# Twenty-two expert-weight slots laid under the front's tensors, with four buffers for the front's split weights

**Profile.** One profiled execution on the slowest core, in us unless ns is written; L12 is line 12 of the kernel. 1 busy time (PEld: TensorE's weight loads), 2 busy tenths in 40 slices (PEclk: granted clock), 3 DMA queues, 4 the chain that ended last, 5 costly groups with the idle time before them and its releaser, 6 DMA issues.

```text
span 446.9 us, 7296 instructions
## 1 busy us (share of the span) xinstructions
PE 381.7 (85%) x2826; PEld 264.7 (59%) x2826; DVE 200.9 (45%) x382; ACT 150.4 (34%) x244; POOL 18.9 (4%) x46
## 2 busy tenths in 40 slices
PE   2999999999999999999949797978797968669681
PEld 2999999798898898898744251525242424114110
DVE  0956386887878673964561132221212222102213
ACT  5842343555655454432311211213131313013004
POOL 1000002100000000000110052000000000000001
PEclk9999999999999999999969999999999999969957
DMA  8993865264356445689797999999999999999942
GB/s 307 415 417 136 367 245 229 95 235 127 118 186 250 131 178 169 230 324 382 292 408 294 420 422 419 416 420 419 420 421 422 418 418 422 421 420 422 419 204 94
DMA packets 21334, 140.26 MB, mean 314 GB/s; under 512 B 2624, under 2 KB 3008, under 8 KB 5312
## 3 DMA queue, kind: packets, MB, share of 16 engines
q1 hardware_dynamic: 20304, 138.34, 77.5%
q10 hardware_dynamic: 1008, 1.62, 1.0%
HBM read 138.90 MB, written 1.05 MB: 313 GB/s over the span
## 4 chain that ended last, share of the span: by engine, by line
PE 71%; DMA 8%; SPq 7%; DVE 6%; ACT 4%; issue 3%; DVEq 0%; POOLq 0%; POOL 0%
PE bank L1163 11%; PE bank L1164 10%; PE bank L1165 10%; PE bank L1499 10%; SPq L495 7%; DMA ring<-in_experts 6%; PE bank L1522 6%; PE bank L1531 6%; PE bank L1472 6%; PE bank L1278 2%; PE bank L1405 2%; PE bank L1407 2%; PE bank L1406 2%; ACT gab L754 2%; DMA ring<-in_front 2%
## 5 line engine op out<-in xcount | busy, mean ns | idle before, releaser
L1163 PE MATMUL bank<-xhi,part 128*128 128x256 f32 x320 | 92.8, 290 | 0.2 <-DVE xlo L792 0.2
L1164 PE MATMUL bank<-xlo,part 128*128 128x256 f32 x320 | 90.5, 283 | 0.0
L1165 PE MATMUL bank<-xhi,part 128*128 128x256 f32 x320 | 90.4, 283 | 0.0
L1499 PE MATMUL bank<-ring,kv 128*32 128x512 f32 x512 | 59.5, 596 | 13.0 <-DMA ring<-in_experts 6.6
L420 DVE TENSOR_TENSOR part<-ring,part 128x2048 fp32r<-128x2048 f32 (+1 forms) x28 | 61.6, 2218 | 7.8 <-ACT part L413 7.8
L1163 PEld LDWEIGHTS bank<-xhi,part 128*128 128x128 f32 x320 | 61.2, 191 | 6.2 <-issue 6.1
L1164 PEld LDWEIGHTS bank<-xlo,part 128*128 128x128 f32 x320 | 61.2, 191 | 0.0
L1165 PEld LDWEIGHTS bank<-xhi,part 128*128 128x128 f32 x320 | 61.2, 191 | 0.0
L413 ACT CAST part<-ring 128x2048 fp32r<-128x2048 f32 (+1 forms) x28 | 51.5, 1850 | 20.0 <-DMA ring<-in_front 20.0
L1115 DVE TENSOR_TENSOR h<-h,bank 128x512 f32<-128x512 f32 x32 | 22.0, 688 | 76.9 <-PE bank L1531 76.9
L1531 PE MATMUL bank<-gab,vbd 128*128 128x512 f32 x64 | 35.3, 677 | 12.5 <-ACT gab L754 12.5
(11 more groups left out here) (235 smaller groups left out, 489.5 us busy)
## 6 DMA issues: line engine op xcount, KB each, us to landing
ring<-in_experts SPq DMA_DIRECT2D x92, 1024.0 KB, 17.6
ring<-in_front SPq DMA_DIRECT2D x30, 1024.0 KB, 7.1
ring<-in_projs SPq DMA_DIRECT2D x4, 512.0 KB, 4.7
ring<-in_front SPq DMA_DIRECT2D x2, 560.0 KB, 17.3
h<-in_x SPq DMA_DIRECT2D x2, 512.0 KB, 3.8
oT<-in_vecs ACTq DMA_DIRECT2D x2, 512.0 KB, 7.8
squares<-in_experts SPq DMA_DIRECT2D x1, 1024.0 KB, 7.1
merged<-in_experts SPq DMA_DIRECT2D x1, 1024.0 KB, 15.2
```

The lines of the kernel that those rows point to most:

```text
L1163: mm(dst, whi, ahi, start=start, stop=False)
L1164: mm(dst, whi, alo, start=False, stop=False)
L1165: return mm(dst, wlo, ahi, start=False, stop=stop)
L1499: ins = mm(bank[0][CAP * e:CAP * (e + 1)], xgT[:, q, CAP * e:CAP * (e + 1)], expert(j, q, e), start=(q == 0), stop=(q == NQ1 - 1))
```

**Starting point.**

- median of 3 runs: 448.46 us (445.97 to 449.43)
- span of the profiled execution: 446.9 us
- TensorE busy: 381.7 us (85%)
- VectorE busy: 200.9 us (45%)
- ScalarE busy: 150.4 us (34%)
- GpSimd busy: 18.9 us (4%)
- moved by DMA: 140.26 MB, mean 314 GB/s

**Reference program.**

```python
def reference(x, ...):                       # x: 1 x 256 x 1024, float32
    h = x
    xn = rms_norm(h, norm1_g)
    proj = xn @ w_in                         # 1024 -> q, kv, gates, pool, conv, merge gates
    q, kv, nsa_g, pool_u, conv_h, conv_b, conv_c, merge_g = jnp.split(proj, split_at, axis=-1)
    y_nsa = nsa_mixer(q, kv, nsa_g, ...) @ w_nsa_proj
    y_pool = pool_mixer(pool_u, ...) @ w_pool_proj
    y_conv = short_conv_mixer(conv_h, conv_b, conv_c, conv_w) @ w_conv_proj
    mg = sigmoid(merge_g).reshape(B, T, 3, D)
    merged = mg[:, :, 0] * y_nsa + mg[:, :, 1] * y_pool + mg[:, :, 2] * y_conv
    h = h + merged @ w_o
    h = h + hier_moe(rms_norm(h, norm2_g), ...)   # 32 experts, 1024 -> 256 -> 1024, top 2 of one group
    return rms_norm(h, final_norm_g)
```

**Patch.** The ring gets 22 slots. Six of them lie under tensors that only the front uses (`xhi`, `xlo`, `merged`, `oT`, `mixed`, the projections), expert chunks go straight there, and the parked copies with GpSimd's work go away. The front's split weights have two sets in place of three, used in turn. Each group of 48 chunks (four blocks) goes over the slots in the order of `AT`, where slots 0 to 3 come three times, slots 4 to 21 twice. SyncE's order of issue is written out.

```diff
-SLOTS = 16
+SLOTS = 22
...
-SLOT_PROJ = 3
-SET_C, SET_B, SET_A = 4, 8, 12
-CHUNK_SET = {CH_Q: SET_A, CH_KV: SET_B, CH_VG: SET_C, CH_UH: SET_A, CH_BC: SET_C,
-             CH_M0A: SET_B, CH_M0B: SET_C, CH_NSA: SET_A, CH_WO: SET_B, CH_WO + 1: SET_A}
-for _i in range(N_MG):
-    CHUNK_SET[CH_MG + _i] = (SET_B, SET_A)[_i % 2]
+SLOT_CMP = 0
+SLOT_FREE = 4
+SLOT_PROJ, SLOT_PROJHI, SLOT_MIX = 7, 8, 9
+SET_A, SET_B = 10, 14
+SLOT_XLO, SLOT_MERGED, SLOT_O, SLOT_XHI = 18, 19, 20, 21
+
+AT = [*range(SLOTS), *range(13), *range(4), *range(13, SLOTS)]
+CHUNK_SET = {n: (SET_A, SET_B)[i % 2] for i, n in enumerate(SPLITS)}
...
+NC = ROUND * NQ
+HELD = {s: [c for c in range(NC) if AT[c] == s] for s in range(SLOTS)}
+def turn(c):
+    return HELD[AT[c]].index(c)
+def earlier(c):
+    return HELD[AT[c]][turn(c) - 1] - (NC if turn(c) == 0 else 0)
...
-            for n in range(N_CHUNKS):
...
+            def early(first, end):
                 for c in range(first, end):
                     sp.dma_start(ring[:, c], experts[c // NQ, c % NQ]).then_inc(expert_in[c], 16)
...
+            front_chunk(CH_UH, 0)
+            front_chunk(CH_CV, 0)
+            front_chunk(CH_CV, 1)
+            front_chunk(CH_UH, 1)
+            projections(0)
+            projections(1)
+            early(SLOT_FREE, SLOT_PROJ)
+            front_chunk(CH_BC, 0)
+            front_chunk(CH_BC, 1)
+            sp.wait_ge(hidp_full, 2)
+            early(0, 2)
+            front_chunk(CH_MG, 0)
+            front_chunk(CH_MG, 1)
+            sp.wait_ge(hidp_full, 4)
+            early(2, SLOT_FREE)
...
+            front_chunk(CH_M0A, 0)
+            front_chunk(CH_M0A, 1)
+            front_chunk(CH_M0B, 0)
+            front_chunk(CH_M0B, 1)
+
+            sp.wait_ge(yc_full, N_MG)
+            early(SLOT_PROJ, SET_A)
+            front_chunk(CH_NSA, 0)
+            front_chunk(CH_NSA, 1)
+            front_chunk(CH_WO, 0)
+            front_chunk(CH_WO, 1)
+            early(SLOT_XLO, SLOT_MERGED)
+            front_chunk(CH_WO + 1, 0)
+            front_chunk(CH_WO + 1, 1)
+
+            sp.wait_ge(wo_used, 1)
+            early(SET_A, SET_A + 2)
+            sp.wait_ge(wo_used, 2)
+            early(SET_A + 2, SET_B)
+            sp.wait_ge(wo_full, 4)
+            early(SET_B, SLOT_XLO)
+            early(SLOT_MERGED, SLOT_O)
+            sp.wait_ge(xn2_done, NT)
+            early(SLOT_O, SLOT_XHI)
+            sp.wait_ge(lgT_full, 1)
+            early(SLOT_XHI, SLOTS)
+
+            for c in range(SLOTS, NC):
+                sp.wait_ge(expert_used, earlier(c) + 1)
+                sp.dma_start(ring[:, AT[c]], experts[c // NQ, c % NQ]).then_inc(expert_in[AT[c]], 16)
...
-            for n, pieces in enumerate(spare):
...
-                    nc.gpsimd.tensor_copy(ring[:, c % SLOTS, i * w:(i + 1) * w], piece[:, at:at + w]).then_inc(expert_in[c % SLOTS], 4)
...
-                return ring[:, (j * NQ + q) % SLOTS, e * 512:(e + 1) * 512]
+                return ring[:, AT[j * NQ + q], e * 512:(e + 1) * 512]
```

More of the change, by code:

```diff
@@ L121, in build @@
         stat = sb("stat", [P, 64])
[L124 to L128, removed]
+        part = {s: over(f"part{s}", [P, SLOT], "ring", s * SLOT) for s in range(SET_A, SET_B + 4)}
+        xhi = over("xhi", [P, KT, T], "ring", SLOT_XHI * SLOT)
+        xlo = over("xlo", [P, KT, T], "ring", SLOT_XLO * SLOT)
+        merged = over("merged", [P, KT, T], "ring", SLOT_MERGED * SLOT)
         qT = sb("qT", [P, REP, T])
@@ L146, in build @@
         otmp = sb("otmp", [P, KVG * NT * HD])
-        oT = sb("oT", [P, REP, T])
+        oT = over("oT", [P, REP, T], "ring", SLOT_O * SLOT)
         gab = sb("gab", [P, 2, 512])
         wg = sb("wg", [P, 2, P])
-        mixed = sb("mixed", [P, 2, 2, T])
+        mixed = over("mixed", [P, 2, 2, T], "ring", SLOT_MIX * SLOT)
         rw = sb("rw", [P, KT, HD])
@@ L170, in build @@
         scT = att[:, 0:512]
-        mixhi = over("mixhi", [P, 1024], "ring", (SET_C + 3) * SLOT)
-        mixlo = over("mixlo", [P, 1024], "mixed")
-        projhi = over("projhi", [P, 2, PROJ], "ring", (SET_C + 1) * SLOT)
+        mixhi = over("mixhi", [P, 1024], "ring", SLOT_MIX * SLOT + 1024)
+        mixlo = over("mixlo", [P, 1024], "ring", SLOT_MIX * SLOT)
+        projhi = over("projhi", [P, 2, PROJ], "ring", SLOT_PROJHI * SLOT)
         projlo = over("projlo", [P, 2, PROJ], "ring", SLOT_PROJ * SLOT)
@@ L189, in build @@
         convh = gb.rearrange("p (a t) -> p a t", a=2)
[L190 to L195, removed]
+        pc = att[:, 512:1024].rearrange("p (a c) -> p a c", c=32)
+        pcT = att[:, 1024:1536].rearrange("p (a q) -> p a q", q=P)
+        mhi = (xhi[:, 0:4], xhi[:, 4:8])
+        mlo = over("mlo", [P, KT, T], "ring", SLOT_MERGED * SLOT)
         qflat = qT[:].rearrange("p r t -> p (r t)")
@@ L209, in build @@
         yN = gab[:].rearrange("p a c -> p (a c)")
-        h2T = over("h2T", [P, KT, T], "xhi")
-        squares = over("squares", [P, KT * T], "xlo")
+        h2T = over("h2T", [P, KT, T], "ring", SLOT_XHI * SLOT)
+        squares = over("squares", [P, KT * T], "ring", SLOT_XLO * SLOT)
         sel = qcur[:].rearrange("p (t e j) -> p t e j", t=NT, e=EB)
@@ L218, in build @@
         hT = hidT[:].rearrange("p a g c -> p (a g c)").rearrange("p (k s) -> p k s", k=HT)
-        spare = ([squares[:]], [mixed[:].rearrange("p b a t -> p (b a t)"), con[:, K_DIST:K_DIST + SLOT // 2]],
-                 [mflat], [h2T[:].rearrange("p k t -> p (k t)")])
-        first_spare = 2 * SLOTS - len(spare)
+        fing = con[:, K_DIST:K_DIST + D]
         ident = con[:, K_ID:K_ID + P]
@@ L244, in build @@
         vec_in = sem("vec_in")
-        chunk_in = {s: sem(f"chunk_in{s}") for s in (0, 1, 2, 3, *range(SET_C, SLOTS, 2))}
+        chunk_in = {s: sem(f"chunk_in{s}") for s in (0, 1, 2, 3, *range(SET_A, SET_B + 4, 2))}
         proj_in = [sem(f"proj_in{i}") for i in range(2)]
         expert_in = [sem(f"expert_in{i}") for i in range(SLOTS)]
-        spare_in = sem("spare_in")
         expert_used = sem("expert_used")
@@ L435, in _, with front_chunk, projections @@
                 last_product[CH_MG + i] = ((ga_full, i + 1), (gb_full, i + 1))
-            def early_experts(first, end, free):
-                sp.wait_ge(*free)
+            def front_chunk(n, half):
+                if before(n):
+                    sp.wait_ge(*last_product[before(n)[-1]][half])
+                c = floats(n)
+                sp.dma_start(raw(n, half)[:, 0:c], front[n, half, :, 0:c]).then_inc(chunk_in[slot(n, half)], 16)
+            def projections(i):
+                if i >= 2:
+                    sp.wait_ge(yc_full, i - 1)
+                sp.dma_start(proj(i), projs[i]).then_inc(proj_in[i % 2], 16)
@@ L451, in _ @@
-            for n in range(N_CHUNKS):
[L452 to L486, removed]
+            sp.dma_start(ident, consts[:, K_ID:K_ID + P]).then_inc(ident_in, 16)
@@ new lines, in _ @@
+            front_chunk(CH_Q, 0)
+            front_chunk(CH_Q, 1)
+            sp.dma_start(con[:, P:], consts[:, P:]).then_inc(con_in, 16)
+            front_chunk(CH_KV, 0)
+            front_chunk(CH_KV, 1)
+            front_chunk(CH_CK, 0)
+            front_chunk(CH_CK, 1)
+            front_chunk(CH_VG, 0)
+            front_chunk(CH_VG, 1)
+            front_chunk(CH_UH, 0)
[3 more added lines that the diff above has]
+            projections(0)
@@ new lines, in _ @@
+            projections(1)
[8 more added lines that the diff above has]
+            early(2, SLOT_FREE)
+            front_chunk(CH_MG + 1, 0)
+            front_chunk(CH_MG + 1, 1)
+            for i in range(2, N_MG):
+                front_chunk(CH_MG + i, 0)
+                front_chunk(CH_MG + i, 1)
+                projections(i)
@@ L491, in _ @@
             with sp.Fori(1, passes * (NB // ROUND)) as r:
-                for c in range(ROUND * NQ):
+                for c in range(NC):
                     b, q = c // NQ, c % NQ
-                    sp.wait_ge(expert_used, r * (ROUND * NQ) + (c - SLOTS + 1))
-                    sp.dma_start(ring[:, c % SLOTS],
-                                 rounds[bass.ds(r % (NB // ROUND), 1), b, q].rearrange("o p c -> (o p) c")).then_inc(expert_in[c % SLOTS], 16)
+                    sp.wait_ge(expert_used, r * NC + (earlier(c) + 1))
+                    sp.dma_start(ring[:, AT[c]],
+                                 rounds[bass.ds(r % (NB // ROUND), 1), b, q].rearrange("o p c -> (o p) c")).then_inc(expert_in[AT[c]], 16)
             for half in range(2):
@@ L556, in _ @@
                                         rt[:, 10, t].unsqueeze(1).to_broadcast([P, GROUPS, PER_GROUP]), ALU.mult).then_inc(comb_ready, 1)
-            pool.wait_ge(spare_in, 16 * sum(len(pieces) for pieces in spare))
-            for n, pieces in enumerate(spare):
[L560 to L565, removed]
-                    nc.gpsimd.tensor_copy(ring[:, c % SLOTS, i * w:(i + 1) * w], piece[:, at:at + w]).then_inc(expert_in[c % SLOTS], 4)
```

(15 more changed lines are left out.)

**Predicted.** The expert-weight stream was taken to set the end: the loop's start plus what is not yet loaded then. 448.5 + 4.4 (9.4 lost, 5.0 gained) + 11 + 1 = 465 us, 456 to 471 us in 8 of 10 cases.

**Outcome.** Slower: a run takes 5.7% more time than it did.

The changed kernel takes 472.65 us (471.5 to 474.81) against 447.4 us for the kernel before (four runs, 445.97 to 449.43), a ratio of 1.0567 (95% interval 1.0535 to 1.0599). The profiled execution has a span of 469.7 us against 446.9.

What follows compares the result with a forecast made beforehand.

Steps and rivals of the forecast that it cites:

- Two more chunks resident at the start of the loop: Expert loop: 22 chunks resident at its start where 20 were, 2 x 2.49 = 5.0 us less to stream.
- The stream was to stand still for 9.4 us: Expert loop: chunks 35 to 38 need chunks 22 to 25 used; chunk 39 reached near 290.2, not 280.8 us.
- The attention projection was to start 11 us later: Front: late cast of w_o's second half, from 180.5 to about 191.7 us, moves the next product from about 185 to 196.
- 1 us had been allowed for the clock: After the late attention projection: TensorE restarts from idle, perhaps 1 us more.
- the first half's delay: Front: the first half of w_o's first chunk also comes late, by about 1.9 us, within the 11 us term.
- The front up to the first attention transposes: Start of the kernel: the forecast's sum has no term for this stretch.
- the slices from 246 to 424 us: Expert loop: every slice was read as moving 418 to 422 GB/s, so a 1 MB chunk costs about 2.49 us.
- the lone load's 4.9 us: Front: time a lone load takes from the end of its issue row to its cast, 196.9 to 201.6 us.
- the copies to be off the path: GpSimd's copies of the parked chunks: claimed off the path, with no term in the sum.

**Why the prediction was wrong in size.**

The measured outcome, 472.65 us against 447.4, has one main cause: orders of work that no longer fit the buffers. With fewer buffers for the front's weights and slots that come round unevenly, loads come later than before, and what stands behind them in a fixed order waits with them. The largest part is one cast on ScalarE: with the casts of w_o moved behind the attention split, and nothing else, the kernel took 458.12 us, 14.5 us less, of which the stretches around the attention projection account for 14.1 us in the profiled executions. The others are the order of issue in the expert loop (9.5 us) and in the front (3.7 us). With all three orders changed, and slots and buffers left as the change has them, the kernel took 443.85 us, 28.8 us less and 0.8% under the kernel before (ratio 0.9922, 0.9896 to 0.9948).

- Two more chunks resident at the start of the loop were to save 5.0 us. With the three orders changed the loop took 209.6 us against 214.8, so 5.2 us, but that the two numbers agree is luck. Only 2.4 us of it lie in the stream, up to the last wait for first-layer weights: the four slots that come round after 13 chunks do so a second time, and the stream lost about 2.5 us there, an estimate from slices of 391 and 352 GB/s in a stream of 419. The other 2.8 us lie behind that wait, where TensorE's granted clock was 0.80 in place of 0.69. Two chunks at 2.49 us less that second wait come to the 2.4 us; no run parts them.
- The stream was to stand still for 9.4 us at the four slots that come round after 13 chunks, 4.4 us net. Right: the loop grew by 4.8 us, with slices of 330 and 192 GB/s in a stream of 419; with six other chunks issued ahead of those four alone, the kernel took 463.18 us, 9.5 us less. That this is so near to 9.4 is partly luck: of the 10.2 us by which the loop was shorter in the profiled executions, 7.6 us lie in the stream and 2.6 us in the end behind it, at a granted clock of 0.79 in place of 0.68.
- The attention projection was to start 11 us later, because ScalarE casts the late second half of w_o's first chunk ahead of the attention split. Right in mechanism, short in size: that stretch grew by 12.4 us, and the one behind it, where 1 us had been allowed for the clock, by 1.6 us, so 14.0 in place of 12. The term that was mis-sized is the first half's delay, taken as 1.9 us: TensorE stood still for 2.19 us on it, and the 16 small products behind it took 3.02 us against 1.95 before, 3.3 us together. The granted clock over the whole stretch was 0.84, no level of its own but part of the time at 1.2 and part at 2.4 GHz. With the casts moved, the stretch behind the merge gates was as short as before.
- The front up to the first attention transposes was given no change. This step failed: it took no account of the order in which SyncE's queue serves the loads. The change issues seven expert chunks among the front's own loads. The conv gates' first half, with three of them ahead of it, reached its cast at 58.02 us, and TensorE stood still for it at 59.3 to 62.5 us; a half of the first merge chunk, with five ahead, took 12.97 us to its cast, and VectorE's work for the first transposes stood behind it. The stretch grew by 3.9 us. With the seven issued later the two loads came 7.12 and 7.65 us sooner, 3.1 of the 3.9 us were back, and the kernel took 468.94 us, 3.7 us less. The Trainium skill, in "DMA: Bandwidth & Descriptors", section "Queues, rings and completion order", says that each DMA engine takes up the descriptors of a ring in ring order; the traces are in keeping with it, as the second of these loads arrived at 62.83 in place of 70.48 us when the five chunks ahead of it and the two behind it were issued later.

Two readings in the prediction were off without moving the sum: the slices from 246 to 424 us show 416 to 422 GB/s and not 418 to 422, and the lone load's 4.9 us is 4.7 us by the two times given for it (196.9 and 201.6). The changed kernel's trace gave 4.9 us for that load, from the product's end to the cast (192.73 to 197.63 us).

In sum, 16.5 us had been forecast over 448.5 and the traces show 22.8. The missing early wait is 3.9 of the 6.3 us between them, the clock and the first half 2.0, the loop 0.4. The medians differ by 25.25 us, 2.4 more than the two profiled executions; the runs of either kernel spread over more than 3 us (445.97 to 449.43 and 471.5 to 474.81), so this rest is not split further. The range ended at 471 us; with 3.9 us more in the sum and at both its ends it would have run to 474.9 us and held the time.

GpSimd's busy time went from 18.9 to 9.7 us. The prediction took the copies to be off the path. No run restores them alone; the 2.4 us that the stream gained are accounted for without them by the estimate above, so that they cost nothing is argued and not shown.

**What to carry to other kernels.**

When buffers are cut, list for every load that now comes later the instruction that waits for it, and what stands behind that instruction on its engine: a cast that is early in program order for no need turns a harmless late load into a wait of the whole kernel. Loads for a later stage, put into the same queue ahead of those of the present one, are not free even where their slots are. A ring whose slots come round unevenly is as deep as its shortest turn, 13 here and not 22, unless loads that can go are issued ahead of those that must wait, and at every such turn. And where a gain agrees with a forecast, cut the span behind the last wait before calling the forecast right: here 2.8 us of a 5.2 us gain were the clock of the end.

**What the runs showed of the hardware.**

The same short wait may or may not cost TensorE its clock. In the changed kernel TensorE did nothing from 59.3 to 62.5 us (a gap in its timeline), and the granted clock stayed at 1.00. The windows of the changed kernel:
```profile
60.00:62.00 2.00, 0.00 (x0) 0.00 (x0) 1.98 (x1) 1.68 (x2) 0.00 (x0) 1.00 1.03 426
62.00:64.00 2.00, 1.54 (x13) 1.57 (x14) 1.87 (x2) 1.17 (x3) 0.00 (x0) 1.00 0.97 401
64.00:66.00 2.00, 2.00 (x19) 2.00 (x18) 1.97 (x3) 0.00 (x0) 0.00 (x0) 1.00 1.07 442
```
With the casts of w_o moved, a change that acts only 120 us later, TensorE did nothing from 59.7 to 62.9 us, as long as before:
```profile
60.00:62.00 2.00, 0.00 (x0) 0.00 (x0) 1.56 (x1) 1.68 (x3) 0.00 (x0) 1.00 0.98 406
62.00:64.00 2.00, 1.12 (x5) 1.15 (x6) 1.87 (x2) 1.59 (x3) 0.00 (x0) 0.53 1.04 430
64.00:66.00 2.00, 2.00 (x11) 2.00 (x10) 1.97 (x3) 0.00 (x0) 0.00 (x0) 0.50 1.01 418
```
Here the clock fell to 0.50, which is 1.2 GHz, and 11 products ran in 2 us where 19 had. The first transposes came at 86.72 us in place of 83.95, 2.8 us later. The Trainium skill, in "TensorE: Matmul & The Clock Gate", Part 1, gives these two levels, 1.2 GHz for an idle array and 2.4 GHz for a busy one; the trace agrees with the levels, and the traces show that two waits of nearly the same length, 3.14 and 3.16 us, ended on different ones. In the kernel with all three orders changed, which has neither this wait nor the one on w_o, the granted clock was 1.00 in every stretch shown up to the projection.
